# Seven products instead of eight for pairs of projection tiles in a one-chip SSD and short-convolution layer

## The chip, the cores and the metric

One Trainium2 chip, one program on its 8 cores. The metric is the device time of the slowest core in microseconds (us). All cores run the same instructions on different rows; no core waits for another.

## The reference, cut to what matters

```python
u = layer_norm(x) * (1 + scale) + shift          # shift, scale, gate from c @ w_mod + b_mod
proj = u @ w_in                                  # z, xbc, dt, sc_b, sc_c, sc_x, sc_g
xbc = silu(causal_depthwise_conv(xbc, conv_ssm_w, conv_ssm_b))   # 4 taps
y = ssd_chunked_scan(xh * dt, dt * a_head, bm, cm) + d_skip * xh
y_a = (rms_per_group(y * silu(z)) * ssm_norm_w) @ w_branch_a
y_b = (silu(sc_g) * sc_b * causal_depthwise_conv(sc_c * sc_x)) @ w_branch_b
g_a, g_b = split(sigmoid(u @ w_gate + b_gate))
out = layer_norm(ALPHA * x + gate * ((g_a * y_a + g_b * y_b) @ w_out), ln_g, ln_b)
```

All is float32; x is 1024 x 1024, the inner width 2048, with 8 groups of 256 channels and 32 heads.

## The kernel before, in words

Each core writes 128 rows of the output. The scan needs everything ahead of them, so each core computes the B and x parts of xbc for all 1024 positions (what lies ahead of the sequence is masked), and all else (z, C, the short convolution's three inputs, the gates, both branch products and the output product) for its own 128 rows only.

**Precision.** Products with `u` run as three TensorE products of rounded parts: high by high, high by low, low by high (`three`, L1088 to L1091). ScalarE writes the high part of a weight unit of 1024 columns (`split_hi`, L494, L504), GpSimd or now and then VectorE the low part (`split_lo`, L672 and L799). Windows of C, SCC and SCX (132 columns), WB and WO use plain float32 weights.

**Tiles.** 24 tiles of 128 channels by 1024 positions: for each group g one of B (tile 3g) and two of x (3g+1, 3g+2). Jobs P and Q of tile i are the two halves of 512 positions, each 8 contraction blocks by 3 products of 128x512 into `pair[i % 2]` (`tile_part`, L1093). Then come the first tap (ScalarE, L566), three more (VectorE, L884), silu (L576), transposes (T, L1229) and their scaling (L911). A, state, y, yT are the scan of a group (L1282 to L1309), WA its branch product. Z, SG, SB and GT are blocks of 512 columns for the own rows, 24 products each (`unit_block`, L1102). PSUM has `pair` (4 banks), `tbs` (2) and `ows` (2).

**Order.** `schedule()` (L82) writes one list of jobs, and every engine walks it; each engine executes its instructions in order. Blocks Z, SG, SB, GT and the nine steps of the output gate's vector (`mod`, L785) are spread over the tiles 3 to 22; GT 0, WB, the last WA and WO are the end. In the first stage (L1143 to L1157) tiles 0 and 1 are multiplied one block of `u` after the other, as shift and scale of each block become known from `w_mod`; job dt (L1196, 32 products) follows it.

**Buffers.** SyncE loads in order: three raw units, freed when the low part is written (L417), five units of high and low parts, three windows (L444), and near the end eight more raw units where `u` was. `u` takes 64 KB a partition.

## Time and profile before

| | us |
|---|---|
| timed runs of the kernel before (3) | 543.45, 544.91, 600.53; median 544.91 |
| profiled execution: its span, first to last instruction, slowest core | 542.6 |
| profiled execution: spans of the 8 cores | 539.7 to 542.6 |
| TensorE busy, VectorE busy, ScalarE busy, GpSimd busy | 513.3, 261.1, 231.6, 298.0 |

For the profiled execution the page gives only the span. Between it and the median of the timed runs lie 2.3 us, between it and the fastest of them 0.9. Busy time of TensorE counts overlapping matmuls once; the mean duration of one matmul (0.39 us) is longer than the distance to the next, and the distance is what counts.

### The profile page before, as it was taken

How to read it: one execution, taken by the hardware profiler on the slowest of the kernel's cores; microseconds unless marked ns; L12 is line 12 of the kernel's file. 1: busy time of each engine (PE TensorE's matmuls, PEld its weight loads, DVE VectorE, ACT ScalarE, POOL GpSimd, SP SyncE). 2: the span in 40 equal slices, each digit the busy share in tenths (PEclk: the TensorE clock that was granted, in tenths of full speed). 3: DMA queues.
4: the chain of work that ended last, by engine and by line, in shares of the span. 5: the costliest groups of instructions: out<-in, count | busy, mean ns of one | idle time of the engine just before them, and what ended most of it. 6: DMA issues, size and time to landing. Idle time of an engine off the chain costs nothing.

```text
span 542.6 us, 6992 instructions; the slowest of 8 cores (539.7 to 542.6 us)
## 1 busy us (share of the span) xinstructions
PE 513.3 (95%) x2568; PEld 423.1 (78%) x2568; DVE 261.1 (48%) x403; ACT 231.6 (43%) x309; POOL 298.0 (55%) x427
## 2 busy tenths in 40 slices
PE   2289999999999999999999999999999999999994
...
DVE  2889767143426055516424641464244427136635
...
GB/s 229 330 331 277 100 113 156 156 194 161 34 163 225 156 120 81 274 188 97 228 197 77 43 228 181 75 108 146 95 156 40 149 111 148 98 116 228 336 289 39
DMA packets 26341, 87.79 MB, mean 162 GB/s; under 512 B 2882, under 2 KB 3138, under 8 KB 26308
## 3 DMA queue, kind: packets, MB, share of 16 engines
...
## 4 chain that ended last, share of the span: by engine, by line
PE 92%; DMA 4%; SPq 1%; DVE 1%; ACT 0%; issue 0%; DVEq 0%; ACTq 0%
PE pair L1089 15%; PE pair L1091 15%; PE pair L1090 15%; PE ows L1239 8%; PE ows L1089 5%; PE ows L1091 5%; PE ows L1090 5%; PE tbs L1294 4%; DMA w_sc<-w_mod 4%; PE tbs L1229 4%; PE ows L1114 3%; PE pair L1150 3%; PE pair L1157 1%; PE ows L1256 1%; PE tbs L1302 1%; PE tbs L1140 1%
## 5 line engine op out<-in xcount | busy, mean ns | idle before, releaser
L677 POOL TENSOR_TENSOR w_lo<-raw,w_hi 128x256 fp32r<-128x256 f32 x344 | 250.8, 767 | 181.8 <-ACT w_hi L504 181.7
L1089 PE MATMUL pair<-u,w_hi 128*128 128x512 f32 x352 | 139.8, 397 | 0.0
L1091 PE MATMUL pair<-u,w_lo 128*128 128x512 f32 x352 | 137.3, 390 | 0.0
L1090 PE MATMUL pair<-u,w_hi 128*128 128x512 f32 x352 | 137.2, 390 | 0.0
L884 DVE SCALAR_TENSOR_TENSOR cv<-pair,par,cv 128x1023 f32<-128x1023 f32 (+2 forms) x72 | 92.0, 1279 | 25.7 <-ACT cv L566 24.0
L504 ACT CAST w_hi<-raw 128x1024 fp32r<-128x1024 f32 x87 | 88.3, 1044 | 30.8 <-DMA raw<-w_units 30.4
L1091 PEld LDWEIGHTS pair<-u,w_lo 128*128 128x128 f32 x352 | 66.1, 188 | 14.0
L1089 PEld LDWEIGHTS pair<-u,w_hi 128*128 128x128 f32 x352 | 66.1, 188 | 13.4 <-issue 0.2
L1090 PEld LDWEIGHTS pair<-u,w_hi 128*128 128x128 f32 x352 | 66.2, 188 | 13.2 <-issue 0.2
L911 DVE TENSOR_TENSOR xw<-tbs,wdec 128x512 f32<-128x512 f32 x32 | 20.6, 686 | 92.0 <-PE tbs L1229 92.0
L576 ACT ACTIVATE cv<-cv 128x1024 f32<-128x1024 f32 x23 | 24.3, 1060 | 81.9 <-DVE cv L884 81.8
L566 ACT ACTIVATE cv<-pair,par 128x1024 f32<-128x1024 f32 x24 | 29.0, 1212 | 69.7 <-PE pair L1091 67.2
L1239 PE MATMUL ows<-u_win,w_win 128*128 128x132 f32 x384 | 46.5, 276 | 0.0
L1239 PEld LDWEIGHTS ows<-u_win,w_win 128*128 128x128 f32 x384 | 45.2, 190 | 0.5
L1089 PE MATMUL ows<-w_hi,u 128*128 128x512 f32 x96 | 38.4, 400 | 0.0
L1091 PE MATMUL ows<-w_hi,u 128*128 128x512 f32 x96 | 37.5, 391 | 0.0
L1090 PE MATMUL ows<-w_lo,u 128*128 128x512 f32 x96 | 37.4, 390 | 0.0
L1005 DVE SCALAR_TENSOR_TENSOR ya<-ows,y_rstd,ya 128x512 f32<-128x512 f32 x12 | 9.0, 746 | 48.9 <-PE ows L1091 48.9
L602 ACT COPY bt<-tbs 128x512 f32<-128x512 f32 (+1 forms) x16 | 7.7, 535 | 46.6 <-PE tbs L1229 46.6
L1294 PE MATMUL tbs<-xw,bt 128*128 128x256 f32 x112 | 25.5, 379 | 0.0
L1229 PEld LDWEIGHTS tbs<-ident,cv 128*128 128x128 f32 x184 | 21.5, 141 | 3.1
L1229 PE MATMUL tbs<-ident,cv 128*128 128x128 f32 x184 | 24.0, 272 | 0.0
...
## 6 DMA issues: line engine op xcount, KB each, us to landing
raw<-w_units SPq DMA_DIRECT2D x92, 512.0 KB, 4.3
w_win<-w_windows SPq DMA_DIRECT2D x24, 512.0 KB, 6.1
w_sc<-w_mod SPq DMA_DIRECT2D x16, 512.0 KB, 20.8
raw_tail<-w_units SPq DMA_DIRECT2D x12, 512.0 KB, 10.5
xt<-x SPq DMA_DIRECT2D x8, 512.0 KB, 11.3
wm<-w_mod_gate SPq DMA_DIRECT2D x8, 512.0 KB, 4.6
...
x_own<-x SPq DMA_DIRECT2D x1, 512.0 KB, 9.9
```

The lines of the kernel that those rows point to most:

```text
L504: a_.copy(hi_unit(n), raw_unit(n)).then_inc(hi_done, 1)
L566: a_.activation(cv[:, i % CV, :], pair[i % 2][:], ACT.Identity, bias=par[:, CONV_B + ct:CONV_B + ct + 1], scale=par[:, 4 * ct + 3:4 * ct + ...
L576: a_.activation(cv[:, i % CV, :], cv[:, i % CV, :], ACT.Silu).then_inc(silu_s, 1)
L677: last = g_.tensor_tensor(lo_unit(n)[:, j, cs], raw_unit(n)[:, j, cs], hi_unit(n)[:, j, cs], ALU.subtract)
L884: v.scalar_tensor_tensor(out=tile[:, k:SEQ], in0=pair[i % 2][:, 0:SEQ - k], scalar=par[:, c4 + 3 - k:c4 + 4 - k], in1=tile[:, k:SEQ], op0= ...
L911: ins = v.tensor_tensor(xw[:, 4 * k:4 * k + 4, cols].rearrange("p c (h d) -> p c h d", h=2), bank[:].rearrange("p (c h d) -> p c h d", c=4 ...
L1089: mm(bank, s_hi, m_hi, start=start, stop=False)
L1090: mm(bank, s_hi, m_lo, start=False, stop=False)
L1091: return mm(bank, s_lo, m_hi, start=False, stop=stop)
L1229: last = tr(bank[:, P * c:P * (c + 1)], cv[:, i % CV, HALF * h + P * c:HALF * h + P * (c + 1)], ident[:])
L1239: last = mm(bank[:, 0:WIN], w_win[:, w % WIN_RING, P * k:P * (k + 1)], u_win[:, k, :], start=k == 0, stop=k == KT - 1)
L1294: mm(bank[:, 0:GW], bt[:, c, :], xw[:, c, :], start=c == 0, stop=c == CH - 2)
```

## The change

- Tiles 4 to 23 are ten pairs (2 to 11). A pair is a 2x2 block product (two tiles; two halves of the contraction, 512 each; two halves of the positions), done by Strassen's seven products. Each product M is 4 contraction blocks by 3 products of 128x512, and has a PSUM bank for itself. VectorE adds weights in place ahead of it (`sum`, 4 per pair, 128x512) and combines the products behind it (c11 to c21, 7 per pair, 128x512); ScalarE copies the first product (`snap`). Tiles 0 and 1 stay as before; tiles 2 and 3 are plain (`N`, four jobs of 24 products).
- `u` is kept as 7 operands for the products (112 KB a partition); four are sums, made and split once, behind tile pair 1 (US, U, UL: 16, 16, 16 instructions).
- The pieces of parts are 512 columns: ten and, at the end, four more. Raw units of all that is not a tile share three buffers (eleven at the end), freed when TensorE has used the unit, as the low part is written over the raw one. A pair's raw tiles have one buffer of their own.
- Z, SG, SB and GT are each cut into four pieces that stand apart in the order. All four GT and all nine gate steps stand behind pair 11. Job dt's 32 products move into the first stage. The silu of the last tile is whole, not in halves. The broadcast of c is read from an SBUF copy (c_b), no longer from PSUM.
- `schedule()` is gone; PE, ScalarE, VectorE, GpSimd and SyncE have a written list each.

```diff
+PRODUCTS = {1: ((0, 0), 0), 2: ((0, 1), 4), 3: ((0, 1), 1), 4: ((1, 1), 6), 5: ((1, 0), 3), 6: ((0, 0), 5), 7: ((1, 0), 2)}
+PE_ORDER = order("""
+first:0 SCC:0 SCX:0 dtT:0 N:0 C:0 N:1 T:0 SCC:1 N:2 SCX:1 decay:0 N:3 C:1 Z:0.0 T:1 M:2.1 T:2 Z:0.1 M:2.2 A:0 Z:0.2
+M:2.6 Z:0.3 M:2.5 state:0 SCC:2 M:2.3 T:3 M:2.7 SCX:2 M:2.4 y:0 SG:0.0 yT:0 M:3.1 T:4 WA:0 M:3.2 A:1 WA:1 M:3.6 C:2
...
+M:4.3 T:7 WA:3 M:4.7 Z:1.1 M:4.4 SCC:4 Z:1.2 M:5.1 T:8 M:5.2 A:2 Z:1.3 M:5.6 state:2 M:5.5 C:3 M:5.3 T:9 y:2 M:5.7 SCX:4
+SB:0.0 M:5.4 yT:2 M:6.1 T:10 WA:4 M:6.2 A:3 WA:5 M:6.6 C:4 M:6.5 M:6.3 T:11 M:6.7 state:3 SB:0.1 M:6.4 y:3 SB:0.2 SB:0.3
...
+M:10.3 T:19 WA:11 M:10.7 Z:3.1 M:10.4 SCC:7 Z:3.2 M:11.1 T:20 M:11.2 A:6 Z:3.3 M:11.6 state:6 M:11.5 SCX:7 M:11.3 T:21
+y:6 M:11.7 C:7 SB:1.0 M:11.4 qT:0 SB:1.1 T:22 WB:0 SB:1.2 yT:6 SB:1.3 GT:0.0 WA:12 T:23 GT:0.1 WA:13 qT:1 WB:2 GT:0.2
+A:7 WB:1 GT:0.3 state:7 GT:2.0 GT:2.1 GT:2.2 y:7 WB:3 GT:2.3 GT:1.0 yT:7 GT:1.1 GT:1.2 GT:1.3 GT:3.0 WA:14 GT:3.1 gate:0
+GT:3.2 mT:0 GT:3.3 WA:15 WO:0 mT:1 WO:2 WO:1 WO:3
+""")
+DVE_ORDER = order("""
+conv:0.1 conv:0.2 conv:0.3 conv:1.1 SCX:0 conv:1.2 dt:0 conv:1.3 UL:0.3 C:0 UL:1.3 sum:2.1 US:0.2 US:1.2 US:2.2 US:3.2
+dt:1 dt:2 dt:3 US:0.5 dt:4 SCX:1 conv:2.1 lo:9 conv:2.2 dt:5 conv:2.3 decay:0 US:1.5 lo:12 UL:2.3 US:2.5 T:1 UL:3.3
+UL:0.5 US:3.5 sum:2.2 UL:1.5 T:2 UL:2.5 lo:15 UL:3.5 conv:3.1 lo:18 conv:3.2 C:1 conv:3.3 sum:2.3 c11:2 s6:2 UL:0.2
+sum:2.4 UL:1.2 UL:2.2 UL:3.2 state:0 u4:2 lo:24 c12:2 sum:3.1 u3:2 conv:4.1 SCX:2 conv:4.2 lo:27 y:0 conv:4.3 yT:0
...
+sum:5.2 conv:9.1 sum:5.3 conv:9.2 T:8 conv:9.3 c11:5 sum:5.4 s6:5 lo:68 state:2 u4:5 C:3 sum:6.1 c12:5 y:2 conv:10.1
+u3:5 conv:10.2 SCX:4 conv:10.3 lo:72 sum:6.2 yT:2 c22:5 lo:75 T:10 WA:4 c21:5 sum:6.3 sum:6.4 conv:11.1 WA:5 conv:11.2
+c11:6 conv:11.3 s6:6 lo:81 C:4 u4:6 lo:84 c12:6 T:11 lo:86 conv:12.1 u3:6 conv:12.2 sum:7.1 state:3 conv:12.3 sum:7.2
...
+u4:11 SCX:7 c12:11 y:6 conv:22.1 u3:11 conv:22.2 mod:0 conv:22.3 c22:11 C:7 qT:0 c21:11 T:22 mod:1 conv:23.1 mod:2
+conv:23.2 yT:6 conv:23.3 lo:171 WA:12 SB:1.3 T:23 lo:175 mod:3 qT:1 WA:13 lo:177 mod:4 lo:181 lo:183 GT:0.3 mod:5
...
+ACT_ORDER = order("""
+dt:0 tap:0 hi:4 tap:1 hi:5 SCC:0 hi:6 hi:7 U:0.3 silu:0 U:1.3 T:0 exp:0 SCC:1 silu:1 ln:0 hi:8 tap:2 hi:9 hi:10 U:2.3
...
+SP_ORDER = order("""
+tile:2 tile:3 raw:0 raw:1 raw:2 raw:3 raw:4 tile:4 tile:5 raw:5 raw:6 raw:7 raw:8 raw:9 raw:10 raw:11 raw:12 tile:6
...
+raw:61 raw:62 raw:63 raw:64 raw:65 raw:66 raw:67 raw:68 raw:69 raw:70 raw:71 raw:72 mod:0 mod:1 bias:0 bias:1 raw:73
+raw:74 raw:75 mod:2 xown:0 raw:76 late:0 raw:77 mod:3 raw:78 raw:79 mod:4 raw:80 raw:81 raw:82 raw:83 raw:84 mod:5
+raw:85 raw:86 mod:6 raw:87 raw:88 raw:89 raw:90 bias:2 mod:7 raw:91 raw:92 raw:93 mod:8 raw:94 raw:95 raw:96 bias:3
+raw:97 raw:98 raw:99 raw:100 raw:101 raw:102 raw:103
+""")
...
+        if op == 2:
+            wait_used(eng, ("N", 1))
+            v.tensor_tensor(uf[k][:, 2, 1, :], u_f(4 + k, 1), u_f(k, 1), ALU.subtract).then_inc(done, 1)
...
+            def load_raw(r):
+                before = raw_before[r]
+                if before is None:
+                    if raw_place[r] >= RAWS:
+                        wait_used(sp, ("M", (LAST, 1 if raw_place[r] - RAWS < 4 else 2)))
...
+                    else:
+                        sp.wait_ge(used, slot[job] + 2 * part + 2)
...
+            def load_tile(i):
...
+                elif p and of == 0:
+                    sp.wait_ge(sum_s, 4 * (p - 2))
+                    wait_lo(sp, slot[("M", (p - 1, 3))])
+                elif p:
+                    wait_lo(sp, slot[("M", (p - 1, 4))])
...
+                if step == 1:
+                    dve.wait_ge(pair_in[1], 16 * (p + 1))
+                else:
+                    dve.wait_ge(pair_in[0], 16 * (p + 1))
+                    wait_lo(dve, slot[("M", (p, {2: 1, 3: 2, 4: 5}[step]))])
...
+                v.tensor_tensor(raw_pair[:, dst[0], dst[1], :], raw_pair[:, first[0], first[1], :],
+                                raw_pair[:, second[0], second[1], :], op).then_inc(sum_s, 1)
...
+                elif kind == "c11":
+
+                    dve.wait_ge(snap_s, i - 1)
+                    wait_used(dve, ("M", (i, 2)))
+                    v.tensor_tensor(pair[0][:, 0:HALF], pair[0][:, 0:HALF], snap[:, 0, :], ALU.add).then_inc(str_s, 1)
...
+                elif kind == "c12":
+
+                    wait_used(dve, ("M", (i, 3)))
+                    dve.wait_ge(str_s, steps(i, 3))
+                    v.tensor_tensor(pair[0][:, HALF:SEQ], pair[0][:, HALF:SEQ], snap[:, 0, :], ALU.add).then_inc(str_s, 1)
...
+                elif kind == "c21":
+
+                    wait_used(dve, ("M", (i, 4)))
+                    v.tensor_tensor(pair[1][:, 0:HALF], snap[:, 1, :], pair[1][:, 0:HALF], ALU.subtract).then_inc(str_s, 1)
...
+                elif kind == "M":
+                    p, m = i
+                    op, (of, half) = PRODUCTS[m][1], PRODUCT_BANK[m]
+                    wait_lo(pe, n)
+                    if m == 1:
+                        pe.wait_ge(conv_s, 3 * (2 * p - 1))
...
+                    elif m == 5:
+                        pe.wait_ge(conv_s, 3 * 2 * p)
...
+                    if p == 2 and op in (2, 3, 5, 6):
+                        wait_u_sum_lo(pe, op)
+                    for k in range(4):
+                        f = slice(P * k, P * (k + 1))
+                        last = three(pair[of][:, HALF * half:HALF * (half + 1)], part_of(n, 0)[:, f], part_of(n, 1)[:, f],
+                                     u7[k][:, op, 0, :], u7[k][:, op, 1, :], k == 0, k == 3)
+                    last.then_inc(used, 1)
```

How to read the order lists: `M:5.3` is product 3 of pair 5, `Z:1.2` piece 2 of block Z 1, `conv:9.1` tap 1 of tile 9, `lo:72` the low part of piece 72 by VectorE (all others by GpSimd: 162 of 202), `raw:76` the load of raw unit 76, counted in PE's order (unit 65 is SB:1.1, 76 is GT:0.2, 103 the last of WO). tap, on ScalarE, is the first tap: that of a pair's first tile waits for c12, that of its second for c21. SCC:0 uses PSUM banks that dt's result leaves free once ScalarE has copied it (`dt:0`, two copies).

PE's N:0 waits for the three taps of tile 0, M p.1 for those of the first tile of the pair before, M p.5 for those of its second.

## Rows read from the trace of the kernel before

**Rows 1.** Page, busy time per engine, and slices of PE and DVE.

```profile
PE 513.3 (95%) x2568; PEld 423.1 (78%) x2568; DVE 261.1 (48%) x403; ACT 231.6 (43%) x309; POOL 298.0 (55%) x427
...
PE   2289999999999999999999999999999999999994
...
DVE  2889767143426055516424641464244427136635
```

**Rows 2.** Page, the chain that ended last, shares by engine.

```profile
PE 92%; DMA 4%; SPq 1%; DVE 1%; ACT 0%; issue 0%; DVEq 0%; ACTq 0%
```

**Rows 3.** Busy time by stretch: PE, PEld, DVE, ACT, POOL, clock, DMA share, GB/s.

```profile
60.00:110.00 50.00, 50.00 (x276) 41.19 (x275) 28.40 (x45) 32.71 (x40) 30.15 (x42) 1.00 0.46 138
110.00:113.00 3.00, 3.00 (x15) 2.48 (x14) 2.93 (x3) 0.13 (x1) 0.58 (x1) 1.00 1.04 385
...
110.00:500.00 390.00, 390.00 (x2007) 331.11 (x2006) 168.57 (x251) 159.37 (x208) 234.51 (x321) 1.00 0.46 140
...
500.00:520.00 20.00, 20.00 (x70) 11.62 (x69) 10.19 (x18) 4.62 (x8) 7.23 (x10) 1.00 1.00 327
```

**Rows 4.** Timeline of PE around a change from plain float32 to rounded parts.

```profile
150.59 0.38 PE L1309 MATMUL tbs<-ident,y_g 128*128 128x128 f32 x2
150.72 0.48 PE L1089 MATMUL pair<-u,w_hi 128*128 128x512 f32 x1
151.04 0.39 PE L1090 MATMUL pair<-u,w_hi 128*128 128x512 f32 x1
151.27 0.39 PE L1091 MATMUL pair<-u,w_lo 128*128 128x512 f32 x1
```

**Rows 5.** The chain in order of time: start, duration, what.

```profile
8.97 20.89 DMA w_sc<-w_mod
...
58.58 1.81 PE pair L1157 x8
...
162.35 0.87 PE tbs L1229 x8
163.23 1.80 PE ows L1239 x16
...
170.50 3.02 PE tbs L1294 x14
...
507.60 3.49 PE ows L1114 x8
```

**Rows 6.** Page, costliest groups: count, busy us, mean ns, idle before.

```profile
L677 POOL TENSOR_TENSOR w_lo<-raw,w_hi 128x256 fp32r<-128x256 f32 x344 | 250.8, 767 | 181.8 <-ACT w_hi L504 181.7
...
L884 DVE SCALAR_TENSOR_TENSOR cv<-pair,par,cv 128x1023 f32<-128x1023 f32 (+2 forms) x72 | 92.0, 1279 | 25.7 <-ACT cv L566 24.0
...
L566 ACT ACTIVATE cv<-pair,par 128x1024 f32<-128x1024 f32 x24 | 29.0, 1212 | 69.7 <-PE pair L1091 67.2 <-PE pair L1157 2.4
```

**Rows 7.** Groups by form: operations like those added.

```profile
L820 DVE TENSOR_TENSOR u<-uf,u 128x512 fp32r<-128x512 f32 x9 | 8.8, 989 | 2.0 <-ACT u L525 1.9
...
L950 DVE TENSOR_TENSOR q<-q,ows 128x512 f32<-128x512 f32 x2 | 1.4, 688 | 0.5 <-PE ows L1091 0.5
...
L554 ACT COPY dt_raw<-tbs 64x512 f32<-64x512 f32 x2 | 1.1, 574 | 2.6 <-PE tbs L1197 2.6
```

**Rows 8.** Timeline of DVE: one operation with two SBUF inputs, two times.

```profile
197.85 0.43 DVE L987 TENSOR_TENSOR y_g<-yt,sz 128x256 f32<-128x256 f32 x1
...
509.47 1.00 DVE L987 TENSOR_TENSOR y_g<-yt,sz 128x256 f32<-128x256 f32 x1
```

**Rows 9.** DMA issues: count, KB each, median us from issue to landing.

```profile
raw<-w_units SPq DMA_DIRECT2D x92, 512.0 KB, 4.3
w_win<-w_windows SPq DMA_DIRECT2D x24, 512.0 KB, 6.1
...
raw_tail<-w_units SPq DMA_DIRECT2D x12, 512.0 KB, 10.5
```

More of the change, by code:

```diff
@@ new lines, with o_bank_of @@
+N_RAWS = {"C": 1, "SCC": 1, "SCX": 1, "Z": 1, "WA": 1, "SG": 1, "SB": 1, "GT": 1, "WB": 2, "WO": 2}
+N_TFILLS = {"dtT": 1, "decay": 1, "T": 2, "A": 1, "state": 1, "y": 1, "yT": 1, "qT": 1, "mT": 1, "gate": 2}
+GT_BANKS = (2, 5, 1, 0)
+O_BANKS = {("SCC", 0): 1, ("C", 0): 1, ("WB", 0): 3, ("WB", 1): 3, ("WB", 2): 4, ("WB", 3): 4, ("WA", 14): 5, ("WA", 15): 2,
+           ("WO", 0): 0, ("WO", 1): 0, ("WO", 2): 1, ("WO", 3): 1}
+def o_bank_of(job):
+    kind, i = job
+    if job in O_BANKS:
+        return O_BANKS[job]
+    if kind == "GT":
+        return GT_BANKS[i[0]]
+    if kind in BLOCKS:
+        return 1
+    return 0 if kind in WINDOWS + ("WA",) else None
@@ new lines, in numbered @@
+def numbered():
+    slot, rawn, tfill, ofill = {}, {}, {}, {}
+    n = r = t = 0
+    fills = [1, 1, 0, 0, 0, 0]
+    for job in PE_ORDER:
+        kind, i = job
+        slot[job], rawn[job], tfill[job] = n, r, t
+        n += N_SLOTS.get(kind, 0)
+        r += N_RAWS.get(kind, 0)
+        t += N_TFILLS.get(kind, 0)
+        bank = o_bank_of(job)
+        if bank is not None:
+            again = kind in WHOLE and i % 2 or kind in BLOCKS and i[1]
+            ofill[job] = fills[bank] - 1 if again else fills[bank]
+            fills[bank] += 0 if again else 1
+    return slot, rawn, tfill, ofill, n, r
@@ L137, in tile_kind, with ring @@
+def ring(n_all, n_tail, size, extra, extra_first):
+    own = [(n_tail + k) % size for k in range(size)]
+    more = [size + k for k in range(extra)]
+    tail = more + own if extra_first else own + more
+    place = [n % size if n < n_tail else tail[(n - n_tail) % len(tail)] for n in range(n_all)]
+    before = [max([m for m in range(n) if place[m] == place[n]], default=None) for n in range(n_all)]
+    return place, before
 def tile_kind(i):
@@ L347, in last_unit, with raw_unit, raw_block @@
-    def last_unit(job):
-        return unit[job] + N_UNITS[job[0]] - 1
+    GT_ORDER = [i[0] for kind, i in jobs if kind == "GT" and i[1] == 3]
+    WIN_ORDER = [job for job in jobs if job[0] in WINDOWS]
+    C_ORDER = [i for kind, i in jobs if kind == "C"]
+    SCX_ORDER = [i for kind, i in jobs if kind == "SCX"]
+    assert C_ORDER == SCX_ORDER == list(range(KT))
+    def raw_unit(r):
+        k = raw_place[r]
+        return raw_own[:, k, :] if k < RAWS else raw_more[k - RAWS][:]
+    def raw_block(n):
+        (kind, i), part = slots[n]
+        if kind == "first":
+            return raw_pair[:, part // 2, part % 2, :]
+        if kind in ("N", "M"):
+            of, c = PRODUCTS[i[1]][0] if kind == "M" else PLAIN[i]
+            return raw_pair[:, of, c, :]
+        return raw_unit(rawn[(kind, i)] + part // 2)[:, HALF * (part % 2):HALF * (part % 2 + 1)]
```

1264 lines of the change are left out of this document (707 added, 557 removed), and 10 rows, old and new, of tables (jobs, own).

## The prediction

> **What bounds the kernel now.** I read the page's engine line first: TensorE is busy 513 of 542.6 us, no other engine beyond 55%, and the slices show TensorE at 9 from the fourth slice to the last but one [rows 1]. The chain that ended last agrees: PE 92%, a DMA 4%, everything else a few per cent [rows 2]. The stretches say where: from 60 to 500 us TensorE is busy in every microsecond, VectorE in 45% or so of it, the DMA share is 0.46, and the clock is 1.00 [rows 3]. So time is worth something only if it leaves TensorE's queue, and any microsecond that TensorE newly waits is lost in full. Two places differ: the start, where the chain is the load of w_mod [rows 5], and 500 to 520 us, where the DMA share is 1.00 at 327 GB/s [rows 3].
>
> **The change part by part.**
>
> *Products removed.* A pair took 2 tiles x 2 halves x 8 blocks x 3 = 96 products of 128x512; seven M jobs take 7 x 4 x 3 = 84. Ten pairs save 120. Their distance is 0.227 us (151.27 less 151.04 is 0.23, and six rounds of three take 0.68 each) [rows 4]: **-27.2 us**. All of it is TensorE's path.
>
> *More changes of kind.* Counting the two orders, a plain float32 job is followed by one of rounded parts 48 times before and 68 times after. The first product behind such a change is 0.32 us from the next where 0.23 is usual [rows 4]: 20 x 0.09 = **+1.8**.
>
> *dt in the first stage.* Its 32 products cost TensorE the same there, as the chain is TensorE's from the second block on; I take 0 from it (bounds 0 and -7.3, all 32 hidden). Its weights, 128 KB, go ahead of w_mod on the DMA that starts the chain [rows 5]: at some 330 GB/s **+0.4**.
>
> *The stage behind it.* The first stage ends at 60.4 [rows 5] plus 32 x 0.229 plus 0.4, 68 us. There ScalarE copies dt (2 x 0.57) [rows 7], does tap 0 (1.21) [rows 6], and VectorE begins conv 0.1 at 70.4. What VectorE does before conv 3.3 was done before in 28.4 + 2.9 us (60 to 113 us) [rows 3], 0.7 more for the rest of the last conv and 1.4 for a second SCX. New are 16 US and UL and two weight sums, which I price at 0.8: between 0.69 (L950) and 0.99 (L820, the same operation beside GpSimd), nearer the first as GpSimd rests at times [rows 7]. So 18 x 0.8 + 4 lows of 0.89 = 18.0. It also waits 2 us for N:1 (US:0.2) and 0.8 for exp. Sum 28.4 + 2.9 + 0.7 + 1.4 + 18.0 + 2.8 = 54.2; conv 3.3 ends at 124.6. M 2.5 waits for it. TensorE has up to there N 4 x 5.44, seven jobs of 1.8 (SCC, SCX and C, two each, and decay), M 3 x 2.72, four Z pieces of 1.36, T three times, dtT and A: 51.6 us from the rows on 16 window products (1.80) and on transposes (0.87) [rows 5] and the 0.227. It would be there at 119.6. **+5.0** of waiting. Bounds: 0.69 for an operation makes it 3, 1.26 (0.69 and the 0.57 that an operation beside GpSimd took longer, [rows 8]) 13. Then M 3.1 waits for conv 4, which stands behind u3:2 and y:0 in VectorE's queue: c12 at TensorE's end of M 2.3, u3 only behind M 2.7 (3.6 later), then 3 taps of 1.28 [rows 6], SCX 1.35, a low 0.89, y 1.9; TensorE has T, M 2.7, SCX, M 2.4, y, SG, yT in between, 10.9: **+1.6**.
>
> *A steady pair.* VectorE gets 11 operations (7 x 0.69 with a PSUM operand, 4 x 0.8) and up to five lows: some 12 to 26 us in all per pair, where TensorE has 31.4 to 33.8 (sum of its jobs from M p.2 to the next pair's). That fits by load, 78%; latency is the question. First loop: M p.3 ends, c12 0.69, tap 1.21, conv 3.84 make 5.7, and the work in between in the queue 3 to 5 more; TensorE has 10.9 (pair 5: T 0.8, y 1.3, M 5.7, SCX 1.8, SB 1.4, M 5.4, yT 0.2) to 15. Margin for pair 5 about 1 us, 4 to 7 for pairs 3 and 4, and the pattern repeats every three. Second loop: M 5.4 ends, VectorE does yT, c22, lo:75, T:10 (not before TensorE's T:10, 3.6 later), WA:4, c21, two sums, three taps with WA:5 and c11 among them, 13.8 us; TensorE has M 6.1, T, WA, M 6.2, A, WA, M 6.6, C: 14.1. Margin 0.3, in three pairs of ten. I take **+2** for all (bounds 0 and 20, 2 a pair, by three operations with two SBUF inputs in that queue that each take 1.00 - 0.43 = 0.57 longer [rows 8]). The other engines: GpSimd has 19 to 24 us a pair (2 x 0.77 for a piece) [rows 6], ScalarE 16 to 21; cover for both is the ten pieces, 5 products ahead.
>
> The Trainium skill (SBUF — State Buffer, Who interferes with whom) speaks against the change here: VectorE and GpSimd share a pair of SBUF ports, held by one for a whole instruction, which concerns VectorE operations with two SBUF inputs. By that rule every added two-input operation could cost what y_g did, and the time is the 542 of the first rival; by the mean of L820 it is the 530.5 below. The trace agrees with it in kind: y_g took 0.43 us and 1.00 us [rows 8].
>
> *Raw units.* Three buffers freed by TensorE: where pieces stand close (Z 1.1, SCC 4, Z 1.2) a unit has 8.6 us between release and use; landing 4.3 [rows 9], high 0.57, two lows 3.1 make 8.0. 0 here, with rivals on it.
>
> *The end.* From the end of M 11.1 the loads are 39 raw units, eight gate rows, x_own, two norm rows, bias rows: some 27 MB, 83 us at 327 GB/s, and TensorE has 99 us of work to the end of WO (WB and WO 3.45 each [rows 5], 16 GT pieces at 1.36). But units 73 to 75 wait for SCX 7, C 7 and SB 1.0, so that 38 units of 524 KB are left at 27 us behind M 11.1: 61 us, with 2 to 3 lost on the way the last lands at 90.5; its products begin at 95.7. It fits with 5 us in hand, 2 less the splitting for the GT pieces. T:23 waits for the whole silu: c21, tap, T:22, two gate steps, three taps, yT and silu 12.6 us behind M 11.4, TensorE there at 11.8. **+2** for both (bounds 0 and 10).
>
> *Sum.* -27.2 + 1.8 + 0.4 + 5.0 + 1.6 + 2 + 2 = -14.4. The profiled span of 542.6 becomes 528.2; the median of the runs lies 2.3 above the span, so **530.5 us**, ratio 0.974.
>
> **The rivals.**
>
> *VectorE falls behind.* Each operation with two SBUF inputs waits for GpSimd's, 0.57 longer [rows 8]. In the stage behind the first tiles 22 such operations give 22 x (0.26 to 0.46) = 6 to 10 more, and the third pair kind 1.4 to 2, times ten if other kinds lose too. For it: VectorE goes from 48% to some 65%, GpSimd is never rested for long. Against: before, its mean for L820 is 0.99, not 1.26. Price 8 + 4 = 12 more: 542.
>
> *The lists hide everything.* The waits of 5.0, 1.6, 2 and 2 vanish, since operations overlap at their ends by some 0.06 us and convs can end earlier: 542.6 - 27.2 + 1.8 + 0.4 + 2.3 = 520. Against: 54 us of work on one engine in 51.
>
> *The raw ring binds, slower than before.* One release-to-use of each pair is 8.6 us against 8.0. If a landing takes not 4.3 but 10.5, as those of L417 did near the end [rows 9], TensorE waits 5.6 once in a pair, 56 in ten. Half of that as the mean of 6.1 and 10.5: 3.4 x 10 = 34, giving 530.5 + 34 = 564. It decides from 2.5 us a pair on (25 saved over ten pairs), a landing of 7.4. Against: the DMA share of 0.46 in the stretch [rows 3].
>
> *The end is bound by the DMA.* If it moves 290, not 327 GB/s, the last unit lands 7 us later, and TensorE waits some 5: 536.
>
> *The change does not do what it says:* the products' distance grows because each M job changes bank and operand every 12 products. Nothing in the trace shows such a cost between jobs of one kind. 1 in 100.
>
> **How the numbers follow.** Forecast 0.53 (520 to 538 as its own range); VectorE behind 0.17; all hidden 0.13; end bound 0.11; ring 0.05; the last 0.01. Two per cent, about what a measurement of this kernel can tell from no change, is 534.0 and 555.8. Faster: 0.7 of the forecast, all of the hidden, a fifth of the others: 0.37 + 0.13 + 0.07 = 0.57, and as most bounds lie above my values but none of the sums reaches zero gain without a new bound, 0.58. Slower: most of the ring, 0.04, and a tail of VectorE: 0.05. Within 2%: 0.37. Range 518 to 545: it leaves out the ring and the far ends.
>
> **What would show it.** 84 products for each of ten pairs, TensorE's busy time down to some 488. A wait of M 2.5 for VectorE's taps near 120 us, a short one at M 3.1, then under 1 us a pair, all for conv. VectorE near 340 busy, its two-input operations at 0.7 to 1.0. A DMA share near 1 over the last 60 us with T:23 as the one clear wait. Wrong would be: waits for DMA ahead of ScalarE's casts that reach TensorE, a wait at every M 1 and M 5, or a distance other than 0.227.

## The result, and the profile after

The changed kernel takes 554.19 us (median of its runs; kernel before beside it 544.88). The ratio is 1.0167, 95% interval 1.0131 to 1.0203: slower by 1.7%, 23.7 us above the forecast of 530.5 and 9 us outside the range. Each median includes one run in a slower state of the chip (607.5 and 600.53 us); the ratio is that of the others, 551.65, 552.85 and 555.54 us against 543.45, 544.85 and 544.91. The profiled execution took 551.65 us, its slowest core 549.9 us of span (542.6 before, forecast 528.2). So 21.7 us of the span are to be found.

The page after, busy time by engine, then the slices of TensorE, VectorE, the clock and the DMA share, then the chain by engine. They answer to [rows 1, 2].

```profile
PE 500.1 (91%) x2448; PEld 402.1 (73%) x2448; DVE 395.4 (72%) x573; ACT 274.9 (50%) x455; POOL 345.5 (63%) x423
...
PE   2259989988989999999999999999999999898694
...
DVE  4778766999685858758885687787576658749735
...
PEclk9999999998999999999999999999999999999898
DMA  8996343132424236442423452343335499999941
...
PE 70%; DMA 11%; DVE 8%; POOL 7%; issue 2%; SPq 1%; ACT 1%; DVEq 0%; POOLq 0%; ACTq 0%
```

The 120 products are gone (2448 for 2568). But TensorE's slices, 9 from the fourth on before, now dip at three places: the third slice (5 for 8), several between the sixth and the twelfth (8 for 9), and the last six. The chain, PE 92% before, holds DMA, VectorE and GpSimd. VectorE's busy time has grown by 134 us, not by the 80 I foresaw (340). The stretches of the slowest core, columns as in [rows 3]:

```profile
20.00:68.00 48.00, 38.58 (x179) 29.42 (x179) 37.45 (x49) 27.10 (x49) 39.33 (x44) 1.00 0.71 227
68.00:113.00 45.00, 43.11 (x254) 36.85 (x253) 34.54 (x53) 28.93 (x45) 21.37 (x23) 1.00 0.33 99
113.00:157.00 44.00, 38.69 (x187) 31.04 (x186) 37.49 (x52) 23.20 (x41) 33.89 (x35) 0.96 0.34 114
157.00:427.00 270.00, 269.31 (x1376) 226.47 (x1375) 195.71 (x289) 137.78 (x228) 170.22 (x218) 1.00 0.40 122
427.00:460.00 33.00, 32.65 (x174) 27.63 (x173) 21.14 (x31) 17.77 (x31) 26.01 (x34) 1.00 0.79 222
460.00:500.00 40.00, 37.40 (x154) 25.70 (x153) 28.22 (x38) 16.60 (x29) 25.64 (x33) 1.00 0.99 325
500.00:529.00 29.00, 22.69 (x81) 14.77 (x80) 20.36 (x25) 14.27 (x28) 26.25 (x28) 0.94 0.96 288
```

TensorE idles 5.3 us in 113 to 157, 0.7 in the whole 270 us of the steady pairs, and 2.6 and 6.3 in the last two. Behind the first row, where it idles while the start runs in, the clock is below 1.00 in the two rows with the most idle time, and 1.00 in the others, also in the one with 2.6.

To divide the 21.7 us I take four marks from TensorE's timeline: the first window product, the first product of pair 3, the first transpose of q, and the first product of the last block (L1520):

```profile
72.56 3.87 PE L1594 MATMUL ows<-u_win,raw_own 128*128 128x132 f32 x32 [1.15 <-ACT dt_raw L810]
...
156.57 0.47 PE L1414 MATMUL pair<-u,w_parts 128*128 128x512 f32 x1 [0.78 <-DVE cv L1174]
...
459.52 0.60 PE L1681 MATMUL tbs<-ident,q 128*128 128x128 f32 x4
```

The last mark is 528.66 (chain below). Against them stands the work of the jobs between two marks, priced as in the prediction (0.227 a product, 1.80 a window, 0.87 a transpose group and so on), and the waits that the prediction gave each stage:

| stretch | measured | work | excess | foreseen | missed |
|---|---|---|---|---|---|
| start to 72.56 | 72.6 | (67.6 before) | 5.0 | 0.4 | 4.6 |
| 72.56 to 156.57 | 84.0 | 73.0 | 11.0 | 6.6 | 4.4 |
| 156.57 to 459.52 | 302.9 | 296.2 | 6.7 | 3.8 | 2.9 |
| 459.52 to 528.66 | 69.1 | 56.2 | 12.9 | 2 | 10.9 |

The last column adds up to 22.8 us against the 21.7 to be found, so the pricing of the jobs is good to 1 us; behind 528.66 both kernels need some 21.3 us. The steady pairs came out nearly as foreseen; the two ends and the stage with the sums of u didn't.

The start, in the chain in order of time, and VectorE's timeline at the same place:

```profile
24.86 6.12 POOL w_parts L935 x4
...
32.30 1.38 POOL w_parts L935 x2
...
34.82 3.34 POOL w_parts L935 x2
```

```profile
34.15 1.75 DVE L1045 CUSTOM_DVE_ANT_0 uf<-uf,c_b,par 128x1024 f32<-128x1024 f32 x1
```

GpSimd writes a low part in two halves. Six of the eight halves here take 1.5 to 1.7 us each, two take 0.69; its mean before is 0.77 [rows 6]. Beside them VectorE multiplies w_mod with c, which the change copied from PSUM to SBUF, in 1.75 us. Before, c was read in PSUM, and the same operation took 1.28:

```profile
33.78 1.28 DVE L782 CUSTOM_DVE_ANT_0 w_sc<-w_sc,ows,par 128x1024 f32<-128x1024 f32 x1
```

The stage with the sums of u, VectorE by form in 107 to 136 us (count, busy us, mean ns):

```profile
L646 DVE TENSOR_TENSOR u<-uf,u 128x512 fp32r<-128x512 f32 x8 | 10.2, 1289 | 0.0
L1081 DVE TENSOR_TENSOR lo_own<-raw_own,w_parts 128x512 fp32r<-128x512 f32 x3 | 3.7, 1236 | 0.0
L635 DVE TENSOR_TENSOR uf<-uf 128x512 f32<-128x512 f32 x3 | 3.4, 1144 | 0.0
L1076 DVE TENSOR_TENSOR raw_pair<-raw_pair 128x512 f32<-128x512 f32 x3 | 3.3, 1094 | 0.0
L1238 DVE TENSOR_TENSOR xw<-tbs,wdec 128x512 f32<-128x512 f32 x4 | 2.6, 681 | 0.0
```

The first four read both inputs from SBUF and take 1.09 to 1.29 us; the fifth, of the same size with one input in PSUM, takes 0.68. What comes of it on TensorE:

```profile
129.24 0.39 PE L1416 MATMUL ows<-w_parts,u 128*128 128x512 f32 x1
131.44 0.47 PE L1414 MATMUL pair<-u,w_parts 128*128 128x512 f32 x1 [1.81 <-issue]
...
132.91 0.62 PE L1414 MATMUL pair<-u,w_parts 128*128 128x512 f32 x1
133.33 0.63 PE L1415 MATMUL pair<-u,w_parts 128*128 128x512 f32 x1
```

A wait of 1.8 us: the product is the first of M:2.5, which waits for the convolution of tile 3 in VectorE's queue, and that ends at 131.34 us. A wait of 1.65 us stands 7 us ahead of it, in the middle of Z:0.2, for a low part that VectorE writes. From 132.9 on a product starts every 0.43 us instead of 0.23, for the six products that are left of the job. The granted clock is 0.96 in the stretch from 113 to 157 us, against 1.00 in every stretch of [rows 3]: TensorE works there at the lower of its two levels, 1.2 instead of 2.4 GHz.

The end, the chain in order of time:

```profile
440.54 15.81 DMA wm<-w_mod_gate
...
464.79 14.43 DMA wm<-w_mod_gate
479.25 1.29 DVE acc_g L1058
480.56 0.33 SPq L659
480.94 14.30 DMA raw_own<-w_units
...
495.95 6.42 POOL lo_own L935 x6
502.37 4.44 POOL lo_more L935 x4
...
508.20 9.96 POOL lo_more L935 x10
...
528.66 0.43 PE ows L1520
```

A gate row frees a buffer, SP issues the next, a unit queued behind it lands 14.3 us later (10.5 for the last units before [rows 9]), and then GpSimd splits one block after another, 1.0 to 1.1 us a half. From 508.2 to 518.2 these are the parts of GT:1.3, GT:3.0 and WA:14, and it goes on without a gap to 526.4. TensorE waits for it seven times from 504 on, once for 1.79 us, 6.3 us in all.

### The profile page after: what moved, and what is told of

Read it like the earlier page. It is cut to its first block, busy times and chain, and to the rows that moved or that the text cites. A ratio compares the mean times of both kernels' runs of the same rounds, so it can differ in the third digit from the quotient of the medians.

```text
span 549.9 us, 7338 instructions; the slowest of 8 cores (543.6 to 549.9 us)
## 1 busy us (share of the span) xinstructions
PE 500.1 (91%) x2448; PEld 402.1 (73%) x2448; DVE 395.4 (72%) x573; ACT 274.9 (50%) x455; POOL 345.5 (63%) x423
## 4 chain that ended last, share of the span: by engine, by line
PE 70%; DMA 11%; DVE 8%; POOL 7%; issue 2%; SPq 1%; ACT 1%; DVEq 0%; POOLq 0%; ACTq 0%
PE pair L1414 12%; PE pair L1416 12%; PE pair L1415 12%; PE ows L1594 6%; DMA wm<-w_mod_gate 6%; PE ows L1414 3%; PE tbs L1652 3%; PE ows L1415 3%; PE ows L1416 3%; PE tbs L1584 3%; POOL lo_more L935 3%; DMA raw_own<-w_units 3%; PE pair L1460 3%; DMA xt<-x 2%; POOL w_parts L935 2%
## 5 line engine op out<-in xcount | busy, mean ns | idle before, releaser
L935 POOL TENSOR_TENSOR w_parts<-raw_pair,w_parts 128x256 fp32r<-128x256 f32 x156 | 125.7, 830 | 56.7 <-ACT w_parts L753 56.6
L935 POOL TENSOR_TENSOR lo_own<-raw_own,w_parts 128x256 fp32r<-128x256 f32 x112 | 93.2, 858 | 69.6 <-ACT w_parts L753 69.6
L1414 PE MATMUL pair<-u,w_parts 128*128 128x512 f32 x312 | 126.7, 406 | 3.5 <-issue 1.8
L1416 PE MATMUL pair<-u,w_parts 128*128 128x512 f32 x312 | 123.6, 396 | 0.0
L1415 PE MATMUL pair<-u,w_parts 128*128 128x512 f32 x312 | 123.4, 395 | 0.0
L1414 PEld LDWEIGHTS pair<-u,w_parts 128*128 128x128 f32 x312 | 58.9, 189 | 16.7 <-issue 3.9
L1416 PEld LDWEIGHTS pair<-u,w_parts 128*128 128x128 f32 x312 | 58.9, 189 | 13.9
L1415 PEld LDWEIGHTS pair<-u,w_parts 128*128 128x128 f32 x312 | 59.1, 189 | 12.3
L753 ACT CAST w_parts<-raw_own 128x512 fp32r<-128x512 f32 x84 | 48.6, 623 | 37.9 <-DMA raw_own<-w_units 27.4
L753 ACT CAST w_parts<-raw_pair 128x512 fp32r<-128x512 f32 x78 | 47.5, 621 | 24.3 <-PE ows L1416 9.2
L935 POOL TENSOR_TENSOR lo_more<-raw_more,w_parts 128x256 fp32r<-128x256 f32 x48 | 42.4, 918 | 16.2 <-ACT w_parts L753 16.1
L1594 PEld LDWEIGHTS ows<-u_win,raw_own 128*128 128x128 f32 x384 | 46.2, 190 | 3.1 <-ACT dt_raw L810 1.6
L1594 PE MATMUL ows<-u_win,raw_own 128*128 128x132 f32 x384 | 47.0, 276 | 1.1 <-ACT dt_raw L810 1.1
L1076 DVE TENSOR_TENSOR raw_pair<-raw_pair 128x512 f32<-128x512 f32 x40 | 33.5, 837 | 8.2 <-DMA raw_pair<-w_tiles 4.5
L825 ACT ACTIVATE cv<-pair,par 128x1024 f32<-128x1024 f32 x24 | 29.1, 1211 | 13.5 <-DVE pair L1201 10.7
## 6 DMA issues: line engine op xcount, KB each, us to landing
wm<-w_mod_gate SPq DMA_DIRECT2D x8, 512.0 KB, 14.3
```

What stands on the lines that cost most here:

```text
L753: a_.copy(part_of(n, 0), raw_block(n)).then_inc(hi_done, 1)
L825: a_.activation(cv[:, i % 2, :], pair[i % 2][:], ACT.Identity, bias=par[:, CONV_B + ct:CONV_B + ct + 1], scale=par[:, 4 * ct + 3:4 * ct + ...
L935: last = g_.tensor_tensor(part_of(n, 1)[:, cs], raw_block(n)[:, cs], part_of(n, 0)[:, cs], ALU.subtract)
L1076: v.tensor_tensor(raw_pair[:, dst[0], dst[1], :], raw_pair[:, first[0], first[1], :], raw_pair[:, second[0], second[1], :], op).then_inc(s ...
L1414: mm(dst, s_hi, m_hi, start=start, stop=False)
L1415: mm(dst, s_hi, m_lo, start=False, stop=False)
```

## The experiments

Ratios are against the kernel before, run in turn on the same chip; its median was 543.1 to 544.9 us. As it drifted by over 1 us between the chips, what an edit gives is taken from the difference of two ratios, times 544. Four runs first, one for each suspected place.

**GpSimd's low parts cut short.** Left out: most of the low parts that GpSimd makes for the tiles' products from piece 8 on.

```diff
-                for h in range(LO_PARTS):
-                    cs = slice(LO_COLS * h, LO_COLS * (h + 1))
+                small = n >= 8 and slots[n][0][0] == "M"
+                for h in range(1 if small else LO_PARTS):
+                    cs = slice(0, 16) if small else slice(LO_COLS * h, LO_COLS * (h + 1))
```

> The changed kernel, but GpSimd's low parts of the weights of products M are 16 columns instead of two operations of 256 (from piece 8 on); the rest of those low parts is left as it was, so the sums are not the reference's. Theory (an operation of VectorE with two SBUF inputs and one of GpSimd exclude each other): VectorE's sums and lows of u between 107 and 136 us take 0.7 to 1.0 us instead of 1.2 to 1.5, the waits ahead of Z:0.2, Z:0.3 and M:2.5 (5.7 us) shrink to under 2, the stretch at half clock behind them (2.8 us) goes, and the time falls by 4 to 9 us. Rival (VectorE just has too much to do there): its operations stay at 1.2 to 1.5, the waits stay, the time falls by 0 to 1. The low parts at the end are not changed, so the waits behind M:11.4 stay at 14 us under both.

Measured 549.98, ratio 1.0116 (1.0095 to 1.0137): 2.8 us less than the changed kernel, below what was expected. The mechanism is there: in 107 to 136 us the largest group of VectorE's operations on u takes a third less, with the same operands:

```profile
L646 DVE TENSOR_TENSOR u<-uf,u 128x512 fp32r<-128x512 f32 x10 | 8.6, 882 | 0.0
```

0.88 us for 1.29, with GpSimd less often beside them. The three other groups, beside which GpSimd still splits, stay at 1.05 to 1.14. From the first window to pair 3 all eight cores need 79.4 to 80.6 us, where the changed kernel needs 82.4 to 84.1, which is the 2.8 us. TensorE is busy 41.3 of the 44 us from 113 to 157 with the clock at 1.00:

```profile
113.00:157.00 44.00, 41.33 (x212) 33.81 (x211) 37.48 (x58) 25.01 (x44) 25.60 (x29) 1.00 0.37 120
```

**Short gate rows.** Left out: most of the gate's modulation (six of eight rows load 8 columns of 1024), 3 MB.

```diff
-                    sp.dma_start(wm[m % MOD_RING][:], w_mod_gate[m]).then_inc(mod_in[m % MOD_RING], 16)
+                    cols = slice(0, D if m < MOD_RING else 8)
+                    sp.dma_start(wm[m % MOD_RING][:, cols], w_mod_gate[m][:, cols]).then_inc(mod_in[m % MOD_RING], 16)
```

> The changed kernel, but of six of the eight gate rows (512 KB each) only 8 columns are loaded, so that the gate's vector is wrong; instructions and waits are the same. Theory (the end is bound by what the DMA moves: DMA share 0.95 to 1.00 from 450 to 530 us at about 300 GB/s): 3.1 MB less is 10 us less DMA time, of the 14 us of waits of TensorE behind M:11.4 7 to 10 go, and the time with them. Rival (the splitting into parts by GpSimd and VectorE bounds the end): 0 to 2 us.

Measured 548.96, ratio 1.0065 (1.0038 to 1.0091): 5.5 us less, between the two theories. The loads are part of the end's bound. They are not all of it: TensorE still idles 3.9 us of the 23 after 500.

**dt as a job of its own, c in PSUM.** A whole kernel: the modulation sums read c in PSUM, and dt's 32 products stand behind the stream of the first stage (ScalarE's two copies of their result behind the first taps).

```diff
-                a_.copy(c_b[:, hs], ows[:, hs]).then_inc(c_copied, 1)
...
-                    v.tensor_tensor_reduce(out=w_sc(kt, a), in0=w_sc(kt, a), in1=c_b[:], scale=1.0, scalar=start,
+                    v.tensor_tensor_reduce(out=w_sc(kt, a), in0=w_sc(kt, a), in1=ows[:], scale=1.0, scalar=start,
...
+            for k in range(KT):
+                dt_part(k, 0)
+                dt_part(k, 1).then_inc(streamed, 1)
```

> The changed kernel with the first stage of before: VectorE reads the broadcast c from PSUM, the copy c_b is gone, dt's 32 products come behind the stream, and tap 0 no longer waits for dt. Theory (c_b made the shift and scale operations of VectorE operations with two SBUF inputs, which hold up GpSimd's first low parts, 1.53 us each for 0.77 before): GpSimd's first eight operations take 0.8 each, TensorE's stream starts 3 to 4 us sooner, SCC:0 begins at 68 instead of 72.6, the waits for dt's copy and for tap 0 go; time -4 to -6. Rival (the start is set by the loads of w_mod): SCC:0 within 1 us of 72.6, time -0 to -1.

Measured 547.89, ratio 1.0074 (1.0057 to 1.0091): 5.1 us less, as expected. The first window stands at 66.9 to 69.2 us on the eight cores (70.7 to 72.6 in the changed kernel), on the slowest core at 69.2:

```profile
69.22 3.87 PE L1589 MATMUL ows<-u_win,raw_own 128*128 128x132 f32 x32 [1.15 <-ACT dt_raw L806]
```

**The end's low parts by ScalarE.** Left out: from piece 166 on, the parts that GpSimd made are plain copies, with no remainder taken.

```diff
+                if lo_by_scalar(n):
+                    act.wait_ge(hi_done, n + 1)
+                    a_.copy(part_of(n, 1), raw_block(n)).then_inc(lo_act, 1)
```

> The changed kernel, but the low parts that GpSimd makes from piece 166 (GT:0.0) on are made by ScalarE as a plain copy of the weights, in 0.6 us, so that they hold the whole weight and GpSimd has nothing to do there. Theory (DMA bound end): 0 to 2 us less, waits ahead of GT:1 and GT:3 pieces remain. Rival (GpSimd's low parts bound the end, they stand in its chain between 496 and 519 us): 5 to 9 us less.

Measured 547.62, ratio 1.0071 (1.0053 to 1.0088): 5.2 us less. The theory that the loads alone bind the end is refuted; GpSimd's queue does too.

**Both edits of the end together.**

> Both edits at the end together: six of the eight gate rows are loaded with 8 columns only (part left out: most of the gate's modulation), and the low parts of the last blocks (from piece 166) that GpSimd made are plain copies by ScalarE (the remainder is not subtracted). Alone each took about 5 us off the end (after 554.2; 549.0 and 547.6). Theory that the end of the changed kernel is bound by two separate things, the loads' rate until about 500 us and GpSimd's splitting behind it: together 9 to 11 us off, 543 to 545, stage from the first transposes of q to the last of branch a about 59 us instead of 69. Rival: both edits relieve the same wait, so together no more than 6 to 7, 547 to 548.

Measured 544.21, ratio 0.9995 (0.9983 to 1.0007): 9.4 us less where the parts alone make 10.7, as two separate bounds would have it. On its slowest core:

```profile
500.00:519.00 19.00, 17.43 (x72) 12.43 (x71) 11.26 (x17) 15.56 (x29) 0.00 (x0) 1.00 0.98 295
```

**All four edits.**

> All four edits: the first stage with c read from PSUM and dt's products as a job of their own, GpSimd's low parts of the tiles' seven-product pieces 16 columns wide (left out: most of these low parts), gate rows short, the end's low parts as plain copies by ScalarE. If the time behind the saved products went into four separate places, the gains add: 554.2 - 6.3 (start) - 4.2 (low parts of pair 2 on) - 10 (end, both) = 533 to 535, below the kernel before (544) by 9 to 11, which shows what the 120 saved products give when their side costs are gone. Rival: the places cover for each other (a relief early only makes a later wait longer), and the sum stops at 540 or above.

Measured 536.30, ratio 0.9865 (0.9851 to 0.9879). That is 7.3 us less than the kernel before, 16.4 less than the changed one. The 7.3 flatter the products, as this run also leaves out low parts and 3 MB of loads that the kernel before has; the best whole version below is 3.5 us faster than the kernel before. The parts make 2.8 + 9.4 + 5.1 = 17.3, so the gains add. 7.3 is not 27.2: on its slowest core the stages still hold eight waits of 0.8 to 1.2 us, and the distance of products (below) is 5.

**Work added ahead of the wait.** Product 6 of pair 2 does its first three multiplications three times more.

```diff
+                    if i == (2, 6):
+                        for _ in range(3):
+                            three(pair[of][:, HALF * half:HALF * (half + 1)], part_of(n, 0)[:, 0:P], part_of(n, 1)[:, 0:P],
+                                  u7[0][:, op, 0, :], u7[0][:, op, 1, :], True, True)
```

> The changed kernel with work added: product 6 of pair 2 does its first three multiplications three times more into the same bank (9 multiplications, 2.0 us of TensorE at 0.227 each), in the place ahead of the wait of 1.8 us at 129.6 us behind which multiplications take 0.43 instead of 0.23 us for some 6 us. The output is unchanged. Theory that VectorE ends this wait (convolution of tile 3) and that the idle time before it brings the half clock: the added work fills the wait and the half clock goes, -2 to -3 us, 551 to 552. Rival A: the half clock has nothing to do with the wait: 0 to +0.3. Rival B: TensorE itself is the bound there: +2.0, 556.

Measured 554.66, ratio 1.0201 (1.0175 to 1.0226), by the ratios 1.8 us more than the changed kernel. The intervals overlap, so the time alone can't tell rival A from rival B; the gain of the theory isn't there. On its slowest core the wait at this place is gone and the products keep their distance:

```profile
131.24 0.40 PE L1416 MATMUL ows<-w_parts,u 128*128 128x512 f32 x1
131.48 0.39 PE L1414 MATMUL pair<-u,w_parts 128*128 128x512 f32 x1
...
156.35 0.47 PE L1414 MATMUL pair<-u,w_parts 128*128 128x512 f32 x1 [0.78 <-DVE cv L1174]
```

The last line is the start of pair 3. To see what a core loses or gains in this stage I take the time from its first window to that mark, and beside it the stretches at half clock, counted as runs of four or more single products of 128x512 that take 0.6 us and more:

| from first window to pair 3 | changed kernel | with the added work |
|---|---|---|
| no such stretch before pair 3 | 82.4, 83.2 (cores 4, 5) | 82.6, 82.6, 82.6 and 83.9 (cores 0, 4, 7 and 6) |
| stretch at 124 to 130 us, behind the wait of 1.65 in Z:0.2 | 82.5 to 82.7 (cores 0, 1, 3) | 84.2 to 84.9 (cores 1, 2, 3, 5) |
| stretch at 130 to 135 us, behind the wait of 1.8 | 84.0 to 84.1 (cores 2, 6, 7) | none |

So filling the wait took the slow products away at that place (three cores had them, none has) and cost next to nothing on three of the four cores where the wait was really there (82.6 us; core 6, with 83.9, waits longer for y later in the stage). On the four cores where slow products come earlier they had already used up the wait: in the changed kernel M:2.5 waits 0.2 to 0.3 us there, not 1.8. On those the added 2.0 us cost 1.4 to 2.4, as rival B has it. The table also prices the half clock: a stretch ahead of a wait that VectorE ends costs nothing, one behind it 0.8 to 1.7 us. On the slowest core slow products also follow pair 3, at 157.5 to 160.

In the kernel before no core has such a stretch. In the changed one all eight have one or two, of 4 to 8 products each, between 124 and 158 or between 506 and 521 us, all behind waits; with all four edits seven of eight have none, though waits of 0.8 to 1.2 us are left. So the half clock comes with TensorE's waits, but not with every one, and which one brings it differs from core to core.

**Five low parts from GpSimd to VectorE.** A whole kernel, on the first stage of the third run; VectorE's order (GpSimd's loses the five).

```diff
-state:7 lo:185 WB:0 mod:6 y:7 lo:189 lo:191 GT:2.3 lo:193 WB:1 yT:7 mod:7 GT:1.3 WB:2 lo:199 mod:8 mix:0 lo:201 lo:203
+state:7 lo:185 WB:0 mod:6 y:7 lo:187 lo:189 lo:191 GT:2.3 lo:193 WB:1 yT:7 lo:195 mod:7 lo:197 GT:1.3 WB:2 lo:199 mod:8 mix:0 lo:201 lo:202 lo:203 lo:205
```

> A full version: the first stage as in the third run (c from PSUM, dt's products behind the stream), and five low parts of the last blocks (pieces 187, 195, 197, 202, 205) moved from GpSimd to VectorE, which makes one in 0.7 to 1.2 us where GpSimd takes two halves of 1.0 to 1.2 each. If GpSimd's queue sets the end (it runs without a gap from 502 to 521 us in the third run): 5 x 2.2 = 11 us less of its queue of which the loads' rate lets 2 to 4 us through: 544 to 546 from 547.9. Rival: the two engines share the path to SBUF and the moved parts cost the other's operations as much: no gain, 547 to 549.

Measured 545.34, ratio 1.0021 (1.0005 to 1.0036): 2.9 us less than the third run, so GpSimd's queue is a bound of the end, and two engines on one path to SBUF still do better than one.

**Late loads moved.** The core's rows of x and the two norm rows, 1.5 MB, go behind the last weight unit in SP's order. First on top of the run before:

```diff
-raw:74 raw:75 mod:2 xown:0 raw:76 late:0 raw:77 mod:3 raw:78 raw:79 mod:4 raw:80 raw:81 raw:82 raw:83 raw:84 mod:5
+raw:74 raw:75 mod:2 raw:76 raw:77 mod:3 raw:78 raw:79 mod:4 raw:80 raw:81 raw:82 raw:83 raw:84 mod:5
...
-raw:97 raw:98 raw:99 raw:100 raw:101 raw:102 raw:103
+raw:97 raw:98 raw:99 raw:100 raw:101 raw:102 raw:103 xown:0 late:0
```

> A full version: the one with the new first stage and five low parts on VectorE (545.3), and the loads of the core's own rows of x and of the two norm rows (1.5 MB, issued at 455 to 459 us, used only from about 530 us on) moved behind the last weight unit. If the rate of the loads (295 to 330 GB/s, share 0.97 to 1.02 from 440 to 510 us) sets the end, 1.5 MB at 310 GB/s is 4.8 us, and by the run with short gate rows (3 MB less took 5.3 us off) 2.6 to 4.8 come through: 540.5 to 543, under the kernel before (544). Rival: behind the last unit the rows land too late for the last stage: they are issued at 516 us, land by 530, and if they don't, 0 or slower.

Measured 540.03, ratio 0.9935 (0.9919 to 0.9951): 4.7 us less again, and the first whole version below the kernel before. TensorE waits for GpSimd once from 500 us on where the changed kernel waited seven times:

```profile
508.18 0.50 PE L1410 MATMUL ows<-w_parts_tail,u_own 128*128 128x512 f32 x1 [1.98 <-POOL lo_more L931]
```

Then alone on the changed kernel, two times:

> The changed kernel with the same three loads moved behind the last weight unit and nothing else. DMA theory: 2.6 to 4.8 us off, 549.5 to 551.5 from 554.2. If only GpSimd's splitting set the end of the changed kernel: 0 to 1.

> The changed kernel with the three late loads moved, once more: the run before it had a single undisturbed time (546.5). If that holds: 546 to 548, 7 us under the changed kernel, more than the 4.8 us that 1.5 MB take at 310 GB/s; if it was luck, 549.5 to 551.5.

The first gave 546.46 and 547.53 in its two fastest executions and no ratio; the second 546.48, ratio 1.0055 (1.0042 to 1.0068). That is 6.1 us less for two words moved in a list, more than the 4.8 us that the bytes take at 310 GB/s, where the six gate rows, twice the bytes, gave 5.5. The bytes alone don't say what a load costs, then; it may be which unit stands behind the moved rows. This is not settled.

**Three low parts instead of five.**

> As the first of these three, with three low parts moved to VectorE instead of five (187, 202, 205). VectorE was 9.9 of 10 us busy in 490 to 510 us with five. If VectorE has become the bound there, three are better by 1 to 2 us than five: 539.5 to 541.5. If GpSimd still is, three are worse by 1 to 2: 542 to 544.5.

Measured 541.54, ratio 0.9951 (0.9937 to 0.9965): 0.9 us more than with five, with intervals that overlap. That VectorE had become the bound is refuted; that GpSimd still is can't be told from this pair.

**c kept in SBUF.** This takes the third run apart: dt's products stay behind the stream, and the modulation sums read c from SBUF again.

> Takes apart the two edits of the third run. dt's 32 products stand behind the stream as there, but c's copy in SBUF stays, so that the modulation sums of VectorE read both inputs from SBUF, as in the changed kernel. If the sums' second input in SBUF beside GpSimd's splitting (whose halves take 1.53 us each there instead of 0.80) cost the start: the stream's matmuls begin at 38.2 as in the changed kernel, the first window stands at 72 to 73 us (changed 72.6, third run 68 to 69), and the time stays at 552 to 555. Rival: the place of dt's products in the stream cost it: the first window at 68 to 69, 547 to 549.

Measured 552.05, ratio 1.0159 (1.0145 to 1.0174), and the first window at 74.1. So the place of dt's products and of the copies of their result is worth 0.4 us, and the place of c 4.6. The two operations side by side, with c in SBUF:

```profile
32.69 1.75 DVE L1045 CUSTOM_DVE_ANT_0 uf<-uf,c_b,par 128x1024 f32<-128x1024 f32 x1
...
33.32 3.37 POOL L935 TENSOR_TENSOR w_parts<-raw_pair,w_parts 128x256 fp32r<-128x256 f32 x2
```

And in the third run, with c in PSUM:

```profile
32.39 1.87 POOL L931 TENSOR_TENSOR w_parts<-raw_pair,w_parts 128x256 fp32r<-128x256 f32 x2
32.91 1.27 DVE L1041 CUSTOM_DVE_ANT_0 uf<-uf,ows,par 128x1024 f32<-128x1024 f32 x1
```

1.75 and two halves in 3.37 us against 1.27 and two in 1.87. The place of c costs only beside GpSimd: in the changed kernel the same operation takes 1.27 us at 40.4, with c in SBUF, where GpSimd has only two small operations of 16 columns. These then take 2.47 us together (0.38 in the third run at 34.2).

**The convolution ahead of C:1.** One word moved in VectorE's order of the best version.

```diff
-UL:0.5 US:3.5 sum:2.2 UL:1.5 T:2 UL:2.5 lo:15 UL:3.5 conv:3.1 lo:18 conv:3.2 C:1 conv:3.3 sum:2.3 c11:2 s6:2 UL:0.2
+UL:0.5 US:3.5 sum:2.2 UL:1.5 T:2 UL:2.5 lo:15 UL:3.5 conv:3.1 lo:18 conv:3.2 conv:3.3 C:1 sum:2.3 c11:2 s6:2 UL:0.2
```

> The best version so far (540.0) with one edit in VectorE's order: the convolution of window C:1 (four operations, some 1.3 us) goes behind the last quarter of the convolution of tile 3, which product 5 of pair 2 waits for. If VectorE's queue of sums of u ends that wait (1.8 us before product 5 of pair 2): the wait falls to about 0.5 us, and with it the half clock on most cores: 1 to 3 us off, 537 to 539. Rival: the wait only moves to what needs C:1 or to the next product that needs a sum: 540.

Measured 541.04, ratio 0.9959 (0.9946 to 0.9972): no gain over 0.9935. The edit did its work: the wait before M:2.5 is gone on six cores and 0.45 us on two. But in the version it was made from only core 1 had that wait in full (1.78 us) and core 4 in part (1.22). The six others had slow products ahead of it, at 117 to 123 us, and waited 0.2 to 0.7. The wait of 1.64 us in the block of Z is left; on the slowest core the slow products follow it directly:

```profile
119.63 0.57 PE L1410 MATMUL ows<-w_parts,u 128*128 128x512 f32 x1 [1.64 <-DVE lo_own L1077]
120.00 0.63 PE L1411 MATMUL ows<-lo_own,u 128*128 128x512 f32 x1
```

## Why the prediction was wrong

Its steps, in its order.

*Products removed* held in count (2448) and, nearly, in price. The distance of products did grow, which the prediction had in its last rival and called 1 in 100. Before, 21 products from one L1090 to another take 4.76 us, 0.227 each; after, 9 products from one L1415 to another take 2.09, 0.232 (the same on all eight cores):

```profile
151.04 0.39 PE L1090 MATMUL pair<-u,w_hi 128*128 128x512 f32 x1
...
155.80 0.39 PE L1090 MATMUL pair<-u,w_hi 128*128 128x512 f32 x1
```

```profile
202.06 0.39 PE L1415 MATMUL pair<-u,w_parts 128*128 128x512 f32 x1
...
204.15 0.40 PE L1415 MATMUL pair<-u,w_parts 128*128 128x512 f32 x1
```

It is 2%, some 5 us on the 1,000 products or so between 156 and 460 us, and it explains most of the 6.7 us of that stretch, in which TensorE idles for 1.0. The reason given in that rival, bank and operand changing every 12 products, isn't it: the nine products above are inside one job, with one bank and one operand, and the plain pair (`N`), which changes bank every three products, has 0.232 too. The short low parts, the first stage and all four edits left it at 0.232. Its cause is open.

*dt in the first stage* is the first step that failed. It priced the 32 products (their place is worth 0.4 us by the runs) and the 0.4 us of a load, and overlooked the operand: c moved from PSUM to SBUF, which makes sixteen operations of VectorE with two SBUF inputs beside GpSimd's first splits, at the one place where the chain goes through GpSimd. Priced +0.4, measured +5.0, of which c's place is 4.6 by the runs; 1.15 us of wait for ScalarE's copy of dt's result, before the first window, stands in every version. The prediction cited the rule for the rival and didn't hold it against this line of the diff.

*The stage behind it* was right in mechanism and place: VectorE until the convolution of tile 3, product 5 of pair 2, a short wait at pair 3 (0.78 us and, just before, 0.64 for y, both on VectorE; 1.6 foreseen). The wait of 1.65 us in Z:0.2, for a low part of VectorE's, was not in it. It was mis-sized: 0.8 us an operation foreseen, 1.09 to 1.29 measured, near the upper bound of 1.26. Measured 11.0 for 6.6: 6.0 of it is idle time, about 1.6 the half clock behind the wait (84.0 us on this core from the first window to pair 3, 82.4 on core 4, which has the same waits without it), of which the prediction said nothing, and 0.9 the longer distance.

*A steady pair* held: 2 foreseen, 1.0 us of idle time found (0.7 in seven and a half pairs, 0.35 in the rest), none of it for a DMA. The raw ring bound nothing, so the rival of 564 was wrong, though the time went its way.

*The end* is the step that cost most: 2 foreseen, 12.9 measured. It said 5 us in hand at 327 GB/s. The share of the loads was 0.96 to 0.99 from 460 on, at 325 GB/s to 500 and 288 in the last 29 us, 309 over both; that lies between the forecast and the rival of 290 GB/s, priced 5. What neither had is the second bound in series behind it. A unit that lands late has still to be split, and GpSimd splits GT:1.3, GT:3.0, WA:14 and what follows one after another without a gap from 508.2 to 526.4, with TensorE waiting for it until 518.2; the prediction took one unit's splitting off its margin (2 us), not the queue's. The runs with each edit and with both show the two at 5.5, 5.2 and 9.4 us.

Of the rivals, VectorE beside GpSimd (542) came closest in kind. The Trainium skill (SBUF — State Buffer, Who interferes with whom) says that a VectorE instruction with two SBUF inputs contends with a GpSimd instruction that reads SBUF, and one with at most one such input, outside its 2-port modes, doesn't. The measured numbers agree at three places: 1.28 to 1.75 us with c moved (and 1.27 again with it back in PSUM), 1.29 to 0.88 with GpSimd's parts short, and 0.68 for the form with an operand in PSUM. The rival priced this for the sums of u alone. As GpSimd's halves grow as well, from 0.77 to a mean of 0.83 to 0.92, the rule costs on both queues, and here the second stood on the path twice:

```profile
L935 POOL TENSOR_TENSOR w_parts<-raw_pair,w_parts 128x256 fp32r<-128x256 f32 x156 | 125.7, 830 | 56.7 <-ACT w_parts L753 56.6
...
L935 POOL TENSOR_TENSOR lo_more<-raw_more,w_parts 128x256 fp32r<-128x256 f32 x48 | 42.4, 918 | 16.2 <-ACT w_parts L753 16.1
```
